# Order of transposes and score products on TensorE in the attentions of a two-block transformer kernel

## The chip, the cores and the metric

The kernel runs on one core of one Trainium2 chip. The metric is the device time of one execution, in microseconds (us), lower is better. The profiled execution is a separate one; its span is the time from its first to its last instruction.

## What is computed

The reference runs two transformer blocks on 512 tokens of width 1024, the first one together with 256 context tokens; each block has two layers. The change touches the attentions of the first block only. Layer 0 has 8 query heads that share 2 key/value heads, and layer 1 has 16 query heads that share 4. Cut to what matters:

```python
def dense_gqa_blocks(q, k, v):            # layer 0, 512 queries over 512 + 256 keys
    s = jnp.einsum('bqkgd,btkd->bkgqt', qblk, k) * scale
    p = jax.nn.softmax(s, axis=-1)
    return jnp.einsum('bkgqt,btkd->bqkgd', p, v)

def ctx_attention(q, k, v, sink=None):    # layer 0, 256 context queries over 256 keys
    ...                                   # the same three steps

def window_gqa_blocks(q, k, v, k_ctx, v_ctx, sink):   # layer 1
    # block of 128 queries: its own and the neighbouring blocks of keys (|q-k| <= 128),
    # all 256 context keys, and one sink logit per head, in one softmax
```

All data is float32. The score products use operands split into a high and a low part.

## The kernel before

The kernel is a list of stages. Each stage writes the instruction streams of TensorE, VectorE, ScalarE and GpSimd by hand, with semaphores between them, and the engines meet at the end of a stage. Four of the stages are instances of the class `Attend`: the dense attention of layer 0 (profile time 164 to 247 us), the context attention of layer 0 (250 to 271 us), and the window attention of layer 1 in two halves of the heads (1082 to 1157 us and 1159 to 1234 us). The later attentions belong to other classes (`PairAttend`, `CmpAttend`).

**Units.** The work of an `Attend` stage is cut into units: one head and one block of 128 queries. A turn `j` has U = 8 units in two batches of Z = 4 (two heads times two query blocks). The dense attention has 4 turns, so 32 units, each over six tiles of 128 keys. The context attention has 2 turns, 16 units, each over two tiles. Each window stage has 4 turns, 32 units, over four, five, five and four tiles for query blocks 0 to 3.

For each unit:

- TensorE makes the scores into PSUM (`qk`, matmuls at L2746, in the window stages masks at L2748 too).
- VectorE takes the negated maximum (`neg_max`, L1959, with a sink also L1962).
- ScalarE makes the exponentials and their sum (`exp`, L2016, with a sink also L2019).
- VectorE makes the reciprocal of the sum (`prepare`, L1972, with a sink also L1970).
- TensorE transposes the exponentials, the first half of the tiles into bank 4 (L1917, semaphore `tr_a`) and the rest into bank 5 (L1922, `tr_b`), in `turn_round`.
- VectorE copies bank 4 to SBUF (L1990, semaphore `pt_a`) and ScalarE bank 5 (L2029, `pt_b`).
- TensorE multiplies the transposed exponentials with the values. The products of a batch (L2756 spreads the reciprocals, L2760 multiplies with the values) are dealt out in four slices over the four units that follow the batch (`output`). So from unit 4 on every step holds one slice.

**Lead.** The scores are made ahead. If any unit of the stage is over four tiles, `wide` is true and `slots_qk, by_qk, by_max = 2, 2, 2`: PSUM has two slots for scores and TensorE is two units ahead. Otherwise it is four slots and three units (4, 3, 2). Both window stages and the dense one are wide; only the context attention isn't.

**Order on each engine at step u.** The order is that of the code, and each engine takes its stream in order:

- TensorE: wait for `probs_ready` of u; scores of u + `by_qk`; wait for `prepared` of u and for the copies of u - 1 (`pt_a`, `pt_b`); transposes of u; slice of values.
- VectorE: wait for the scores of u + 2, maximum of u + 2; reciprocal of u + 1; wait for `tr_a` of u, copy of bank 4; at times the finish of a batch (L2767).
- ScalarE: wait for `tr_b` of u, copy of bank 5; exponentials of u + 2.

The queries of a batch are first moved into a common tile by GpSimd (`qs`, L1878), one batch ahead of the scores that read them. In the dense stage GpSimd also computes window means (L2354 to L2368).

Of the kernel before, what the change touches and what calls it, by code (L numbers as in the profile page):

```python
# [136 lines left out]
class Stage:  # L137
# [10 lines left out]
    def tensor(self, pe):  # L148
        pass
# [1626 lines left out]
class Attend(Stage):  # L1776
# [122 lines left out]
    def tensor(self, pe):  # L1899
        k, S = self.kit, self.kit.sems  # L1900

        def qk(j, u):
            a, qi, n, i, tr = self.units[u]
            if self.queries and (u == 0 or self.units[u - 1][2] != n):
                pe.wait_ge(S["q_staged"], j * (4 * self.B) + (self.b_q + 4 * n + 4))
            self.scores(pe, self.sc(u, 1024 if self.wide else 512), j, a, qi).then_inc(S["scores_ready"], 1)

        def turn_round(j, u):
            a, qi, n, i, tr = self.units[u]
            nt = len(self.tiles(qi))  # L1910
            na = (nt + 1) // 2
            pe.wait_ge(S["prepared"], self.g(j, u, "prepared", 1))
            if tr:

                pe.wait_ge(S["pt_a"], self.gt(j, u, "pt_a"))
                for t in range(na):
                    ins = pe.transpose(k.ps[:, 4, t * P:(t + 1) * P], k.probs[:, u % 2, t * P:(t + 1) * P], k.ident[:])  # L1917
                ins.then_inc(S["tr_a"], 1)
                if nt > na:
                    pe.wait_ge(S["pt_b"], self.gt(j, u, "pt_b"))  # L1920
                    for t in range(na, nt):
                        ins = pe.transpose(k.ps[:, 5, (t - na) * P:(t - na + 1) * P], k.probs[:, u % 2, t * P:(t + 1) * P], k.ident[:])  # L1922
                    ins.then_inc(S["tr_b"], 1)

        def unit(j, u, there):

            pe.wait_ge(S["probs_ready"], self.g(j, u, "probs_ready", 1))
            if there(self.by_qk):
                qk(j + (u + self.by_qk) // self.U, (u + self.by_qk) % self.U)
            turn_round(j, u)  # L1930

        def output(j, n, i):
            if i == self.Z:
                return
            if i == 0:

                pe.wait_ge(S["pt_a"], self.gt(j, self.Z * (n + 1), "pt_a"))
                pe.wait_ge(S["pt_b"], self.gt(j, self.Z * (n + 1), "pt_b"))

                pe.wait_ge(S["o_free"], self.gb(j, n, "o_free", -1))  # L1940
            products = self.pv(pe, k.ps[:, 6 + n % 2, :], j, n)
            part = lambda i: len(products) * i // self.Z // 2 * 2 if i < self.Z else len(products)
            for product in products[part(i):part(i + 1)]:
                ins = product()
            if i == self.Z - 1:
                ins.then_inc(S["pv_ready"], 1)

        for u in range(self.by_qk):
            qk(0, u)
        self.steps(pe, unit, output)  # L1950

    def vector(self, dve, chain):
# [1258 lines left out]
```

## Time and profile before

| | us |
|---|---|
| median of 3 runs | 3268.89 (3266.16 to 3269.0) |
| span of the profiled execution | 3261.1 |
| TensorE busy | 3052.8 (94%) |
| VectorE busy | 1622.3 (50%) |
| ScalarE busy | 1042.7 (32%) |
| GpSimd busy | 1096.1 (34%) |

The profile page lists the busy time of each engine, the chain of work that ended last, and groups of instructions. "PE" is the matmul side of TensorE and "PEld" its weight loads. A transpose is a matmul with an identity and so has a weight load too. The timeline lists instructions in order with their start, duration and, in brackets, the idle time ahead of them and what ended it. The table of stretches gives the busy time of each engine between two times and the TensorE clock that was granted there (1.00 is 2.4 GHz, 0.50 is 1.2 GHz). Ends of matmuls are modelled in the profile, so distances here are taken from start to start of weight loads.

### The profile page before, as it was taken

The page shows a single profiled execution, that of the slowest core. Times are in us where ns is not written, and L with a number is a line of the kernel's source. Part 1 is how long each engine was busy: PE and PEld are TensorE (multiplying, and loading weights), DVE is VectorE, ACT ScalarE, POOL GpSimd, SP SyncE. Part 2 cuts the span into 40 slices and gives each one's busy share as a digit, 9 for nine tenths or more (in the row PEclk, how much of TensorE's full clock was granted, in tenths as well). Part 3 has the DMA queues.
Part 4 walks back from the last instruction along what each step waited for, and adds up shares of the span by engine and source line. Part 5 has one row for each costly group of instructions (what it writes and reads, how often), then busy time and mean ns, then how long its engine had stood idle before and what let it go on. Part 6 is the DMA issues. An engine that isn't in the chain of part 4 may idle for free.

```text
span 3261.1 us, 47911 instructions
## 1 busy us (share of the span) xinstructions
PE 3052.8 (94%) x17004; PEld 2460.3 (75%) x17004; DVE 1622.3 (50%) x2705; ACT 1042.7 (32%) x1850; POOL 1096.1 (34%) x634
## 2 busy tenths in 40 slices
PE   6998899999989898999989987999999999899997
PEld 4776688888878666989976755888877856688886
DVE  3466678753345664424246855433242357642423
ACT  4153411111133564322234234322232236532222
POOL 1262232323224212444434500444444401244443
PEclk8999999999999899999999998999999969999999
DMA  7302134433111002222222200232223200022222
GB/s 259 107 13 85 58 122 148 142 126 112 60 50 65 1 1 78 77 90 90 97 71 68 82 10 31 96 97 97 92 84 108 65 1 2 27 97 97 90 97 84
DMA packets 73196, 258.89 MB, mean 79 GB/s; under 512 B 9328, under 2 KB 11888, under 8 KB 70512
## 3 DMA queue, kind: packets, MB, share of 16 engines
q1 hardware_dynamic: 60256, 205.61, 19.2%
q10 hardware_dynamic: 12816, 51.65, 4.6%
q8 instruction: 76, 1.25, 0.2%
q14 instruction: 48, 0.39, 0.0%
HBM read 253.03 MB, written 2.10 MB: 78 GB/s over the span
## 4 chain that ended last, share of the span: by engine, by line
PE 85%; DVE 5%; issue 4%; ACT 2%; POOL 1%; ACTq 1%; DMA 1%; PEld 1%; POOLq 1%; SPq 0%; DVEq 0%; PEldq 0%
PE ps L852 58%; PE ps L818 7%; PE ps L2746 2%; PE ps L2760 2%; PE ps L2111 1%; DVE ps L398 1%; PE ps L2915 1%; PE ps L435 1%; PE ps L1123 1%; PE ps L1917 1%; PE ps L2979 1%; PE ps L1922 1%; ACT w_hi L638 1%; PE ps L2900 1%; POOL w_lo L776 1%
## 5 line engine op out<-in xcount | busy, mean ns | idle before, releaser
L776 POOL TENSOR_TENSOR w_lo<-w_raw,w_hi 128x1024 fp32r<-128x1024 f32 (+1 forms) x373 | 920.9, 2471 | 1748.7 <-ACT w_hi L638 1610.3
L638 ACT ACTIVATE w_hi<-w_raw 128x1024 fp32r<-128x1024 f32 (+1 forms) x373 | 386.3, 1038 | 1187.3 <-PE ps L852 980.0
L852 PE MATMUL ps<-h_hi,w_hi 128*128 128x258 f32 (+2 forms) x1824 | 327.7, 322 | 28.6 <-ACT w_hi L638 15.4
L852 PEld LDWEIGHTS ps<-h_hi,w_hi 128*128 128x128 f32 x1824 | 269.7, 191 | 64.3 <-ACT w_hi L638 17.4
L852 PE MATMUL ps<-h_lo,w_hi 128*128 128x258 f32 (+2 forms) x1824 | 316.9, 316 | 0.0
L852 PE MATMUL ps<-h_hi,w_lo 128*128 128x258 f32 (+2 forms) x1824 | 316.1, 315 | 0.0
L852 PEld LDWEIGHTS ps<-h_lo,w_hi 128*128 128x128 f32 x1824 | 268.1, 190 | 23.3
L852 PEld LDWEIGHTS ps<-h_hi,w_lo 128*128 128x128 f32 x1824 | 267.3, 190 | 23.8
L940 DVE CAST act_hi<-f_t 128x512 f32 (+1 forms) x88 | 167.5, 1904 | 12.6
L852 PE MATMUL ps<-hb_hi,w_hi 128*128 128x512 f32 x672 | 166.8, 390 | 1.8 <-issue 1.8
L852 PE MATMUL ps<-act_hi,w_hi 128*128 128x512 f32 (+1 forms) x660 | 154.9, 376 | 14.3 <-ACT w_hi L638 13.8
L852 PE MATMUL ps<-hb_lo,w_hi 128*128 128x512 f32 x672 | 166.0, 389 | 0.0
L852 PE MATMUL ps<-hb_hi,w_lo 128*128 128x512 f32 x672 | 166.0, 389 | 0.0
L852 PE MATMUL ps<-act_lo,w_hi 128*128 128x512 f32 (+1 forms) x660 | 151.0, 369 | 0.0
L852 PE MATMUL ps<-act_hi,w_lo 128*128 128x512 f32 (+1 forms) x660 | 150.1, 368 | 0.0
L852 PEld LDWEIGHTS ps<-hb_hi,w_hi 128*128 128x128 f32 x672 | 125.7, 188 | 29.9 <-issue 4.0
L852 PE MATMUL ps<-ha_hi,w_hi 128*128 128x512 f32 x472 | 136.3, 433 | 12.7 <-ACT w_hi L638 7.9
L852 PEld LDWEIGHTS ps<-act_hi,w_hi 128*128 128x128 f32 x660 | 116.8, 191 | 40.9 <-issue 11.4
L852 PEld LDWEIGHTS ps<-hb_lo,w_hi 128*128 128x128 f32 x672 | 126.2, 188 | 26.2
L852 PEld LDWEIGHTS ps<-hb_hi,w_lo 128*128 128x128 f32 x672 | 126.2, 188 | 26.2
L675 DVE TENSOR_TENSOR x<-ps,x 128x512 f32 (+1 forms) x64 | 44.3, 692 | 196.8 <-PE ps L852 167.3
L852 PEld LDWEIGHTS ps<-act_lo,w_hi 128*128 128x128 f32 x660 | 117.1, 190 | 21.2
(358 smaller groups left out, 4989.1 us busy)
## 6 DMA issues: line engine op xcount, KB each, us to landing
w_raw<-in_ffn_in SPq DMA_DIRECT2D x176, 512.0 KB, 3.4
mod_row<-in_w_mod_rows ACTq DMA_DIRECT2D x64, 512.0 KB, 4.3
w_raw<-in_ffn_out SPq DMA_DIRECT2D x64, 512.0 KB, 3.4
w_raw<-in_ev_in SPq DMA_DIRECT2D x26, 512.0 KB, 3.5
w_raw<-in_ffn_out SPq DMA_DIRECT2D x32, 384.0 KB, 3.0
w_raw<-in_od_in SPq DMA_DIRECT2D x21, 512.0 KB, 3.4
mod_ring<-in_w_mod SPq DMA_DIRECT2D x8, 1024.0 KB, 14.3
wide_ring<-in_w_mod_wide ACTq DMA_DIRECT2D x8, 1024.0 KB, 4.8
```

The costliest lines, as they stand in the source:

```text
L398: dve.scalar_tensor_tensor(flat(k.ps[:, 6:8]), k.mod_row[:, s, q], 1.0, (k.c_x, k.c_c)[j][:], ALU.mult, ALU.mult, accum_out=k.modv[:, tile ...
L435: ins = pe.matmul(k.ps[:, bank + g, 0:t1 - t0], k.ones[:], squares[:, t0:t1], start=start, stop=stop, skip_group_check=True)
L638: act.activation(k.w_hi[:, s, 0:self.KT * P], k.w_raw[:, s, 0:self.KT * P], ACT.Copy).then_inc(k.sems["w_hi_ready"], 1)
L675: ins = eng.tensor_tensor(dst, src, dst, ALU.add)
L776: ins = pool.tensor_tensor(k.w_lo[:, s, 0:self.KT * P], k.w_raw[:, s, 0:self.KT * P], k.w_hi[:, s, 0:self.KT * P].bitcast(F32), ALU.subtract)
L818: ins = pe.matmul(k.ps[:, self.step * s + g, 0:t1 - t0], w[:, s, c * P:(c + 1) * P], h[:, c, t0:t1], start=(e not in begun), stop=(left[e] ...
L852: ins = pe.matmul(k.ps[:, self.step * s + g, 0:t1 - t0], w[:, s, c * P:(c + 1) * P], h[:, c, t0:t1], start=(n == 0), stop=(n == len(parts) ...
L940: chain.mark(dve.tensor_copy(k.act_hi[:, at, :T], k.f_t[:, :T].unsqueeze(1)))
L1123: pe.matmul(self.bank(n), self.tiles[n].get("rot", self.rot), self.src(n), start=True, stop=True).then_inc(self.kit.sems["rot_mm"], 1)
L1917: ins = pe.transpose(k.ps[:, 4, t * P:(t + 1) * P], k.probs[:, u % 2, t * P:(t + 1) * P], k.ident[:])
L2746: ins = pe.matmul(s[:, c:c + width], k.qs[:, a, q0:q0 + P], keys[:, part, t0:t0 + width], start=(part == 0), stop=(part == 1 and not masks ...
L2760: return made + [lambda i=i, a=a, slot=slot, t=t, c0=c0, c1=c1: pe.matmul(o[64 * a:64 * a + 64, c0:c1], v(a, t), pt[:, n % 2, a, slot, c0: ...
```

## The change

At each step TensorE now makes the transposes of unit u first, and the scores of unit u + `by_qk` behind them. Nothing is added or removed, and no other engine's stream changes. The waits of `turn_round` (for `prepared` of u, `pt_a` and `pt_b` of u - 1) now stand ahead of the scores.

```diff
@@ -1925,9 +1925,9 @@
         def unit(j, u, there):
 
             pe.wait_ge(S["probs_ready"], self.g(j, u, "probs_ready", 1))
+            turn_round(j, u)
             if there(self.by_qk):
                 qk(j + (u + self.by_qk) // self.U, (u + self.by_qk) % self.U)
-            turn_round(j, u)
```

## Rows read from the trace of the kernel before

**Rows 1.** The page: its first line.
```profile
span 3261.1 us, 47911 instructions
```

**Rows 2.** Stretches: a turn of each layer, the first scores, an attention of block two.
```profile
core 0: us, PE busy (x) PEld busy (x) DVE busy (x) ACT busy (x) POOL busy (x), PEclk, DMA share, GB/s
188.30:208.00 19.70, 19.70 (x147) 14.14 (x145) 12.52 (x27) 11.52 (x27) 11.59 (x20) 1.00 0.00 1
...
1115.60:1133.00 17.40, 17.36 (x139) 12.05 (x137) 13.05 (x43) 11.70 (x35) 4.86 (x11) 1.00 0.00 0
...
168.00:170.00 2.00, 1.66 (x6) 1.47 (x7) 0.17 (x1) 1.17 (x4) 0.00 (x0) 0.50 0.00 0
...
1960.00:2008.00 48.00, 36.60 (x216) 25.32 (x216) 33.59 (x89) 24.17 (x80) 0.00 (x0) 0.86 0.00 1
```

**Rows 3.** Timeline of one step of the dense attention (layer 0), clock 1.00.
```profile
183.54 0.76 PEld L2746 LDWEIGHTS ps<-keys,qs 128*128 128x128 f32 x4 [0.39 <-issue]
...
184.25 0.36 PEld L1917 LDWEIGHTS ps<-ident,probs 128*128 128x128 f32 x3
...
184.56 0.96 DVE L1959 TENSOR_REDUCE nm<-ps 128x1 f32<-128x768 f32 x1 [1.09 <-PE ps L2746]
...
185.10 0.63 PEld L2760 LDWEIGHTS ps<-pt,v_tok 128*64 128x64 f32 x8 [0.17 <-issue]
...
185.50 0.54 DVE L1990 COPY pt<-ps 128x384 f32<-128x384 f32 x1
...
186.12 0.76 PEld L2746 LDWEIGHTS ps<-keys,qs 128*128 128x128 f32 x4 [0.39 <-issue]
```

**Rows 4.** Timeline of the dense attention before its first values.
```profile
173.15 0.54 DVE L1990 COPY pt<-ps 128x384 f32<-128x384 f32 x1
...
173.81 0.31 PEld L1917 LDWEIGHTS ps<-ident,probs 128*128 128x128 f32 x3 [0.33 <-issue]
...
174.41 0.76 PEld L2746 LDWEIGHTS ps<-keys,qs 128*128 128x128 f32 x4
```

**Rows 5.** Timeline of the dense attention's first step, clock 0.50.
```profile
168.34 1.35 PEld L2746 LDWEIGHTS ps<-keys,qs 128*128 128x128 f32 x4 [2.59 <-ACT probs L2016]
...
169.63 0.59 PEld L1917 LDWEIGHTS ps<-ident,probs 128*128 128x128 f32 x3
...
170.02 0.96 DVE L1959 TENSOR_REDUCE nm<-ps 128x1 f32<-128x768 f32 x1 [1.54 <-PE ps L2746]
...
170.85 1.11 PEld L2746 LDWEIGHTS ps<-keys,qs 128*128 128x128 f32 x4
```

**Rows 6.** Timeline of weight loads: last scores of layer 0, third and last of layer 1.
```profile
237.52 0.76 PEld L2746 LDWEIGHTS ps<-keys,qs 128*128 128x128 f32 x4 [0.17 <-issue]
...
1085.92 1.36 PEld L2746 LDWEIGHTS ps<-keys,qs 128*128 128x128 f32 x6 [1.24 <-ACT sink_exp L2019]
...
1148.05 0.30 PEld L2746 LDWEIGHTS ps<-keys,qs 128*128 128x128 f32 x2 [0.17 <-issue]
```

**Rows 7.** Timeline of a five-tile and a four-tile step of the window attention.
```profile
1109.29 0.76 PEld L2746 LDWEIGHTS ps<-keys,qs 128*128 128x128 f32 x4 [0.39 <-issue]
...
1110.35 0.82 DVE L1959 TENSOR_REDUCE nm<-ps 128x1 f32<-128x640 f32 x1 [0.78 <-PE ps L2748]
...
1111.55 0.54 DVE L1990 COPY pt<-ps 128x384 f32<-128x384 f32 x1
...
1115.60 0.54 PEld L2746 LDWEIGHTS ps<-keys,qs 128*128 128x128 f32 x4 [0.39 <-POOL qs L1878]
...
1116.45 0.69 DVE L1959 TENSOR_REDUCE nm<-ps 128x1 f32<-128x512 f32 x1 [0.20 <-PE ps L2748]
...
1117.63 0.41 DVE L1990 COPY pt<-ps 128x256 f32<-128x256 f32 x1
```

**Rows 8.** Timeline of the context attention: a maximum with no wait ahead of it.
```profile
264.97 0.41 DVE L1959 TENSOR_REDUCE nm<-ps 128x1 f32<-128x256 f32 x1
```

**Rows 9.** The line L1922: who waited for its transposes.
```profile
  ACT pt L2029: 76.3, 110
```

## The prediction

> **What bounds the kernel now.** I read the page first (span 3261.1 us [rows 1]), then the table of stretches over the four attentions that the change touches, then the timeline of single steps. The reader should see in the stretches that TensorE has no gap in a turn in mid-stage: it is busy for 19.70 of 19.70 us in layer 0 and for 17.36 of 17.40 us in layer 1, at clock 1.00, while VectorE and ScalarE are busy for about two thirds [rows 2]. So these stages are bound by TensorE, and what another engine waits for costs nothing. The timeline of one step [rows 3] shows how the engines follow each other. Scores start at 183.54, transposes at 184.25, values at 185.10 and the next scores at 186.12, so such a step takes 2.58 us. VectorE starts the maximum at 184.56, with TensorE's scores as its releaser, and its copy of the transposes only at 185.50, behind that maximum. The transposes that the copy reads were made long before that. The lead of two units hides this: while VectorE works through the maximum and the copy, TensorE has values and the next scores to do.
>
> **The change, part by part.** It removes and adds no instruction. It moves the scores of unit u + `by_qk` behind the transposes of u, and with them it moves the scores behind two waits: for the reciprocal of u and for the copies of u - 1. Behind these waits are queued, on TensorE, the scores and the slice of values. Who waits for the scores is VectorE's maximum of u + 2, and behind that maximum, in VectorE's own queue, stand the reciprocal of u + 1 and the copy of u. The transposes of u + 1 wait for exactly that copy. In the three wide stages this closes a ring in which nothing overlaps: scores of u + 2, maximum of u + 2, copy of u, transposes of u + 1, scores of u + 3. Its length is the new period of a unit.
>
> **The ring in layer 0.** From the start of the scores to the maximum: 184.56 - 183.54 = 1.02 us. From the maximum to the copy: 185.50 - 184.56 = 0.94. The copy: 0.54 [rows 3]. From the end of a copy to the transposes that waited for it: 173.81 - (173.15 + 0.54) = 0.12. Six transposes up to the next scores: 174.41 - 173.81 = 0.60 [rows 4]. The sum is 3.22 us a unit. TensorE's slice of values (186.12 - 185.10 = 1.02 [rows 3]) lies in the ring's gap, after the scores (0.71) and before the transposes, with 3.22 - 0.71 - 1.02 - 0.60 = 0.89 us to spare, so it costs nothing. Today the average of a turn is 19.70 / 8 = 2.46 us a unit [rows 2].
>
> **The ring in layer 1.** Half of the units have five tiles, half have four. Five: scores to maximum 1.06, maximum to copy 1.20, copy 0.54 [rows 7], handover 0.12, and five transposes at 0.10 each, 0.50 [rows 4]; sum 3.42. Four: 0.85 + 1.18 + 0.41 [rows 7] + 0.12 + 0.40 [rows 4] = 2.96. Four-tile units whose copy is of three tiles lie a tenth above this and some five-tile units a tenth below; the mean is 3.19 us, against 17.4 / 8 = 2.17 today [rows 2].
>
> **The clock.** At the first scores of a stage the granted clock is 0.50, the 1.2 GHz level, after an idle stretch; it is so in the 2 us from 168 [rows 2]. There the way from scores to maximum takes 170.02 - 168.34 = 1.68 us and the six transposes 170.85 - 169.63 = 1.22 [rows 5]. The ring is then longer by 0.66 + 0.62 = 1.28 us: 4.50 in layer 0. Today TensorE works with few gaps from 168.3 on and is at full clock some 4 us later. In the new order the first units have no slice of values, so TensorE works in only (1.35 + 1.22) of 4.50 us, 57%. I see no row in which the clock rose at that share, so I take the low clock until the slices of values fill the gap: the four intervals up to unit 6, and one more. Bounds: 0 and 5 such intervals in each stage, and more below as a rival.
>
> **The sum.** Between the third scores of a stage (unit 2, the first inside a step) and the last (unit 31) lie 29 intervals.
> - Dense attention: 5 x 4.50 + 24 x 3.22 = 99.8 us. Today it is 237.52 - 168.34 = 69.2 [rows 5, 6]. The first transposes now also stand ahead of the third scores: 1.22 us and some 0.3 for the reciprocal and the handover, 1.5. Together +32.1.
> - Window attention, one half: 29 x 3.19 + 5 x 1.28 = 98.9, plus 1.2 for the first transposes (four instead of six), less 1148.05 - 1085.92 = 62.1 [rows 6]. Together +38.0. The other half runs the same code at the same sizes: another +38.0.
> - Context attention: three units ahead, four slots. The maximum of u + 2 needs scores that were issued a step earlier, and it starts without a wait [rows 8]. The ring isn't closed, and transposes and scores only change places. I take 0, with bounds of -2 and +2 us (16 units at a tenth of a us, the size of a handover [rows 4]).
> - The ends of the stages: after the last scores the transposes of unit 30 wait for the same copy as today, 2.62 us behind the scores by the ring, and 2.6 today. Nothing.
> - Covers: GpSimd has to move the queries of a batch within a batch's time, and its window means run beside. It is busy for 11.6 of 19.7 us in layer 0 [rows 2]; a longer batch gives it more room. No transfer is moved, since TensorE's stream holds none, and the weights of the next product wait for the stage's end anyhow.
>
> The sum is 32.1 + 76.0 + 0 = 108 us. On the profiled span it makes 3261.1 + 108 = 3369; the median of the runs is 7.8 us above that span, so I say 3268.9 + 108 = **3377 us**, 3.3% slower. With no interval at the low clock it would be 15 x 1.28 = 19 less: 3358. If each handover were also 0.1 us shorter than I read, 87 intervals take off 9 more: 3349.
>
> **Rivals.**
> - **The clock falls in mid-stage.** TensorE will be busy for 2.46 / 3.22 = 76% of a turn in layer 0 and for 68% in layer 1, in place of all of it. A stage with such a share exists: in the differential attention of the second block TensorE is busy for 36.60 of 48 us (76%), and the mean clock is 0.86 [rows 2], so 28% of that time was at the low level. Against it: the idle pieces there are unequal, and here they would be even, about 1 us in each period. At 28% of the other 72 intervals the price is 20 x 1.28 = 26 us: 3403. At half of them, 46 us: 3423. The Trainium skill (TensorE: Matmul & The Clock Gate, Part 4) says that transposes don't count as activity for the clock the way other matmuls do. By that the low level would come more easily in these stages than TensorE's busy share suggests; no row here shows it by itself, as transposes are always mixed with products.
> - **The full clock comes at once.** Then the first intervals cost 3.22 and not 4.50: 3358 us, as above. For it: layer 1 starts its second half while the clock is still high. Against it: it falls soon after.
> - **Not slower.** The transposes come earlier, so ScalarE's copies, which wait for them for 76.3 us in 110 places [rows 9], and the exponentials behind them start earlier. If the maximum of u + 2 didn't have to wait for scores that stand behind the transposes, which is so when the lead is three units, the ring would be open and the step would stay TensorE's sum. It decides at a lead of more than two: in the wide stages it is two. If it held there, the time would be 3269, or at best the few gaps of the first steps less, some 4 us: 3265.
> - **It doesn't do what it says.** TensorE could start the scores past the waiting transposes, and the order would be the old one: 3269. The waits stand in TensorE's stream ahead of the scores, and today's transposes start 0.12 us behind the copy they wait for, with the work queued behind them held too [rows 4]. The Trainium skill (TensorE: Matmul & The Clock Gate, Part 2) says that only weight loads are pulled ahead while the matmuls stay in program order, and that the queues of VectorE and ScalarE are strictly in order. The trace agrees: the copy at 185.50 stands behind the maximum although its input was long there [rows 3].
>
> **How the numbers follow.** The forecast (the ring, the clock low only in the first intervals): 0.60. The clock also falls in mid-stage: 0.28. The full clock from the start: 0.09. Not slower, of either kind: 0.03. The likeliest gives 3377 us. For 8 in 10 I take the range from 3350 (the full clock from the start, handovers a little shorter) to 3412 (past the 3403 of a clock like the differential attention's). A measurement of this kernel can tell about 0.2%, 6.5 us, from no change. Faster by more than that needs more gaps of TensorE than there are: 0.01. Within it: 0.02. Slower: 0.97.
>
> **What the profile after would show.** Right: in the wide stages the scores start every 3.2 us (layer 0) and every 3.0 to 3.4 us (layer 1), the transposes at L1917 have VectorE's copy (L1990) as releaser in nearly every step, TensorE has a gap of about 1 us ahead of them, and the context attention has kept its length. The stage of layer 0 is about 32 us longer, each of layer 1 about 38 us, and all that follows is only shifted. Wrong: if the gap ahead of the transposes is missing or its releaser is ScalarE, the ring is another. If the table of stretches shows a clock under 1.00 in mid-stage, the first rival has come in. If the context attention moved by more than 2 us, its bound was wrong.

## The result and the profile after

| | before | after |
|---|---|---|
| median, us | 3267.5 (3263.5 to 3269.0, 4 runs) | 3376.4 (3361.1 to 3381.3, 4 runs) |
| span of the profiled execution | 3261.1 | 3379.5 |
| mean granted clock of the span | 0.962 | 0.949 |
| TensorE busy | 3052.8 | 3079.8 |
| VectorE busy | 1622.3 | 1623.7 |
| ScalarE busy | 1042.7 | 1048.1 |

The ratio is 1.0333, with a 95% interval of 1.0304 to 1.0362: the change costs 109 us by the medians and 118.4 us between the two profiled spans. The profiled execution is the slowest of the four, and in these four the time follows the clock: 3381.3 and 3378.9 us at 0.949, 3373.9 at 0.951, 3361.1 at 0.958. From the page of after:

```profile
PE 3079.8 (91%) x17004; PEld 2483.1 (73%) x17004; DVE 1623.7 (48%) x2705; ACT 1048.1 (31%) x1850; POOL 1096.8 (32%) x634
```

The busy times of VectorE, ScalarE and GpSimd are nearly what they were. The added time is waiting, and some of it is TensorE at its low clock. The timeline of one step of the dense attention after the change, which answers to [rows 3] (start, duration, instruction, idle time ahead of it and what ended it):

```profile
204.63 0.76 PEld L2746 LDWEIGHTS ps<-keys,qs 128*128 128x128 f32 x4
...
205.53 0.63 PEld L2760 LDWEIGHTS ps<-pt,v_tok 128*64 128x64 f32 x8
205.64 0.96 DVE L1959 TENSOR_REDUCE nm<-ps 128x1 f32<-128x768 f32 x1 [1.39 <-PE ps L2746]
...
206.58 0.54 DVE L1990 COPY pt<-ps 128x384 f32<-128x384 f32 x1
...
207.24 0.31 PEld L1917 LDWEIGHTS ps<-ident,probs 128*128 128x128 f32 x3 [1.08 <-issue]
207.27 0.52 PE L1917 MATMUL ps<-ident,probs 128*128 128x128 f32 x3 [0.65 <-DVE pt L1990]
...
207.84 0.76 PEld L2746 LDWEIGHTS ps<-keys,qs 128*128 128x128 f32 x4
```

This is the ring, link by link: scores to maximum 1.01, maximum to copy 0.94, the copy 0.54, copy to transposes 0.12, transposes to the next scores 0.60; 207.84 - 204.63 = 3.21 us. VectorE sits idle for 1.39 us ahead of its maximum, and TensorE now for about 1 us ahead of its transposes. The slice of values (205.53) lies in the gap and costs nothing. The same in a five-tile step of the window attention, which answers to the upper half of [rows 7]:

```profile
1158.19 0.76 PEld L2746 LDWEIGHTS ps<-keys,qs 128*128 128x128 f32 x4
...
1159.26 0.82 DVE L1959 TENSOR_REDUCE nm<-ps 128x1 f32<-128x640 f32 x1 [1.68 <-PE ps L2748]
...
1160.46 0.54 DVE L1990 COPY pt<-ps 128x384 f32<-128x384 f32 x1
...
1161.14 0.52 PE L1917 MATMUL ps<-ident,probs 128*128 128x128 f32 x3 [0.91 <-DVE pt L1990]
...
1161.61 0.76 PEld L2746 LDWEIGHTS ps<-keys,qs 128*128 128x128 f32 x4
```

The next scores start at 1161.61, so the period is 3.42 us. The line L1917 (transposes) over the whole run says who held TensorE:

```profile
L1917 PE MATMUL ps<-ident,probs x272: 272/299/476, 169.0 to 1340.9; 128*128 128x128 f32 x136
its engine sat idle before it (us, times) until:
  DVE pt L1990: 116.7, 107
  issue: 107.2, 87
```

VectorE's copy stands first, 107 times. The same line in the kernel before:

```profile
  DVE pt L1990: 3.8, 13
```

The 107.2 us put down to "issue" are the weight loads' side of TensorE; where both are shown, as at 207.24 and 207.27 above, it is the same wait, so the two don't add up. The stretches (columns as in [rows 2]) show the rest:

```profile
184.00:188.00 4.00, 2.33 (x10) 1.88 (x10) 1.48 (x3) 1.46 (x3) 0.26 (x1) 0.50 0.00 0
188.00:192.00 4.00, 3.04 (x21) 2.38 (x20) 1.48 (x3) 1.48 (x3) 0.00 (x0) 0.79 0.00 0
...
205.00:230.00 25.00, 19.10 (x142) 13.51 (x141) 12.53 (x26) 12.36 (x26) 11.60 (x20) 1.00 0.00 1
...
1138.00:1142.00 4.00, 2.92 (x14) 1.91 (x12) 1.54 (x5) 1.35 (x4) 0.00 (x0) 0.50 0.00 0
1142.00:1146.00 4.00, 3.50 (x19) 2.51 (x17) 1.62 (x5) 1.34 (x4) 2.42 (x5) 0.50 0.01 4
1146.00:1150.00 4.00, 4.00 (x23) 2.53 (x24) 1.74 (x6) 1.34 (x4) 0.00 (x0) 0.64 0.00 0
...
1284.00:1288.00 4.00, 3.50 (x17) 2.10 (x16) 1.62 (x5) 1.29 (x5) 1.59 (x4) 0.50 0.00 0
```

TensorE, busy for 19.70 of 19.70 us before [rows 2], is busy for 19.10 of 25.00. In the dense attention it works at 1.2 GHz up to some 188 us, in the window attention's first half, which begins at 1114, up to some 1148. In the second half it does so up to some 1260 and again around 1286, in mid-stage.

**Where the 118.4 us of the span are.** I timed each wide stage from the third scores to the last, start to start of their weight loads (the context attention from the first to the last), and took the same 29 intervals at their mid-stage lengths for the part that is there at full clock. What remains I put down to the low clock; the granted clock of the stretches bears that out, but for 0.4 us.

| | before | 29 intervals at full clock | what remains | transposes ahead of the third scores | added |
|---|---|---|---|---|---|
| dense | 69.2 | 92.6 | 5.8 | 1.3 | 30.5 |
| window, half 1 | 62.1 | 92.3 | 8.1 | 1.1 | 39.4 |
| window, half 2 | 62.7 | 92.3 | 10.1 | 1.1 | 40.8 |
| context | 15.5 | | | | 0.1 |

Together that is 110.8 us: 83.2 of the ring, 23.6 of the low clock, 0.4 of one slow instruction, 3.5 of the first transposes, 0.1 of the context attention. The slow instruction stands in the first window half, at 1198.16 and full clock: one L1962 on VectorE took 0.58 us where its median is 0.16, while GpSimd copied keys beside it (L2840), and the interval was 3.35 us where it is 2.93 in another turn. The end of the window stage moved by 1345.6 - 1234.1 = 111.5, the 0.7 us more lying outside the timed parts. The other 6.9 us came after it, where nothing was changed. The stretches from that point on, before and after:

```profile
1234.10:2011.20 777.10, 724.15 (x4138) 592.64 (x4138) 390.56 (x678) 247.29 (x398) 268.97 (x118) 0.97 0.22 70
2011.20:3261.10 1249.90, 1193.06 (x6002) 944.51 (x6002) 524.22 (x798) 398.32 (x711) 461.76 (x219) 0.96 0.24 76
```

```profile
1345.60:2126.80 781.20, 728.28 (x4138) 595.48 (x4138) 390.64 (x678) 247.03 (x398) 268.94 (x118) 0.96 0.21 69
2126.80:3379.50 1252.70, 1195.53 (x6002) 947.38 (x6002) 524.30 (x798) 398.75 (x711) 462.13 (x219) 0.96 0.23 76
```

The instruction counts are equal, VectorE and ScalarE are busy for the same time, and TensorE for 4.1 and 2.5 us longer, with the clock at 0.96 and not 0.97 in the first pair. These two stretches are 4.1 and 2.8 us longer. With the same instructions that points to the clock; why it was lower in code that hadn't changed, no run was made to tell.

### The profile page after: what moved, and what is told of

The parts are those of the page before. It is cut to its first block, busy times and chain, and to the rows that moved or that the text cites. A ratio compares the mean times of both kernels' runs of the same rounds, so it can differ in the third digit from the quotient of the medians.

```text
span 3379.5 us, 47923 instructions
## 1 busy us (share of the span) xinstructions
PE 3079.8 (91%) x17004; PEld 2483.1 (73%) x17004; DVE 1623.7 (48%) x2705; ACT 1048.1 (31%) x1850; POOL 1096.8 (32%) x634
## 4 chain that ended last, share of the span: by engine, by line
PE 80%; DVE 8%; issue 5%; ACT 2%; POOL 1%; ACTq 1%; PEld 1%; DMA 1%; POOLq 1%; DVEq 1%; SPq 0%; PEldq 0%
PE ps L852 55%; PE ps L818 6%; PE ps L2746 2%; PE ps L1917 2%; DVE nm L1959 2%; PE ps L2111 1%; DVE ps L398 1%; PE ps L2915 1%; DVE pt L1990 1%; PE ps L435 1%; PE ps L1123 1%; PE ps L2979 1%; PE ps L1922 1%; ACT w_hi L638 1%; PEld ps L852 1%
## 5 line engine op out<-in xcount | busy, mean ns | idle before, releaser
L852 PEld LDWEIGHTS ps<-h_hi,w_lo 128*128 128x128 f32 x1824 | 267.0, 190 | 23.4
L1959 DVE TENSOR_REDUCE nm<-ps 128x1 f32<-128x768 f32 (+3 forms) x112 | 85.8, 767 | 175.7 <-PE ps L2748 112.1
L1917 PE MATMUL ps<-ident,probs 128*128 128x128 f32 x272 | 60.1, 323 | 101.2 <-DVE pt L1990 94.1
```

The source lines that it names most:

```text
L852: ins = pe.matmul(k.ps[:, self.step * s + g, 0:t1 - t0], w[:, s, c * P:(c + 1) * P], h[:, c, t0:t1], start=(n == 0), stop=(n == len(parts) ...
L1959: ins = dve.tensor_reduce(k.nm[:, u % 4, 0:1], self.sc(u, n), AX.X, ALU.max, negate=True)
```

## The experiments

The theory is the ring: a lead of two units, and scores queued on TensorE behind waits that VectorE can only meet after it has had those scores. The rivals are an order that costs by itself (transposes ahead of scores), a single wait as the cause, another engine, and the clock. Each kernel is the changed one, or the kernel before, with the edit shown; it was timed in turn with the kernel before on one chip, and the ratios stand against that. The groups of runs were on different chips, so across groups the ratios compare better than the microseconds.

**Only the context attention changed.** `wide` is false there alone.

```diff
-            turn_round(j, u)
+            first = not self.wide
+            if first:
+                turn_round(j, u)
             if there(self.by_qk):
                 qk(j + (u + self.by_qk) // self.U, (u + self.by_qk) % self.U)
+            if not first:
+                turn_round(j, u)
```

> The new order in the context attention alone (three units ahead); the three wide stages keep the old order. The theory of the ring (scores of u+2, maximum, copy of u, transposes of u+1, next scores, nothing overlapping, and only where the lead is two units) expects the time of before, 3268 us, within 2 us. The rival, that a step costs more wherever transposes stand ahead of the scores, expects some 16 x 0.7 = 11 us more.

Measured 3266.0 us, ratio 0.9998 (0.9989 to 1.0008). The new order by itself costs nothing where the lead is three units. The theory's number held, and transposes ahead of scores is no price in itself.

**Only the dense attention changed.** The edit is the same with another choice:

```diff
-            first = not self.wide
+            first = self.wide and not self.sink
```

> The new order in the dense attention of layer 0 alone. The ring expects +32 us, 3300 us, with the scores 3.2 us apart in that stage. If the cost lay mainly in the window stages and their sinks and masks, it would be under 20 us.

Measured 3292.6 us, ratio 1.0085 (1.0068 to 1.0102), so +26.7 where 32 was expected. The intervals in mid-stage are 3.21 and 3.15 us, as in the changed kernel; only two, of 4.46 and 3.94, were at the low clock here. The ring's 23.4 us are there, and what is missing is low clock. In the same attention the changed kernel has five such intervals, and the run below with the moved wait has six.

**The waits moved, the transposes left behind the scores.** This parts the waits from the six transposes that the change also puts between two scores.

```diff
             pe.wait_ge(S["probs_ready"], self.g(j, u, "probs_ready", 1))
-            turn_round(j, u)
+            pe.wait_ge(S["prepared"], self.g(j, u, "prepared", 1))
+            pe.wait_ge(S["pt_a"], self.gt(j, u, "pt_a"))
+            pe.wait_ge(S["pt_b"], self.gt(j, u, "pt_b"))
             if there(self.by_qk):
                 qk(...)
+            turn_round(j, u)
```

> The old order of the work on TensorE, scores first, but the waits for the reciprocal of u and for the copies of u-1 stand ahead of the scores. The ring expects a shorter ring without the transposes in it: dense 1.02 + 0.94 + 0.54 + 0.12 = 2.62 us against 2.46 today (+5 us), window 3.19 - 0.45 = 2.74 against 2.17 (58 intervals, +33), and 5 to 10 us for the low clock at the start of the stages: about 3310 us. The rival, that the time of the transposes ahead of the scores is what costs and the waits are met anyway, expects 3268.

Measured 3334.4 us, ratio 1.0211 (1.0194 to 1.0228): +68.5, well over the 42 expected, so this one missed in size. The timeline of a dense step:

```profile
220.22 0.76 PEld L2749 LDWEIGHTS ps<-keys,qs 128*128 128x128 f32 x4 [0.54 <-issue]
221.23 0.96 DVE L1962 TENSOR_REDUCE nm<-ps 128x1 f32<-128x768 f32 x1 [1.23 <-PE ps L2749]
222.17 0.54 DVE L1993 COPY pt<-ps 128x384 f32<-128x384 f32 x1
...
222.93 0.76 PEld L2749 LDWEIGHTS ps<-keys,qs 128*128 128x128 f32 x4 [0.53 <-issue]
```

The period is 2.71 us, not 2.62: from the end of the copy to these scores it takes 222.93 - 222.71 = 0.22, where the transposes follow a copy in 0.12 [rows 4]. The rest of the miss lies mostly in the window halves, where a turn takes 22.6 us, 2.83 a unit where 2.74 was expected, with six intervals each at low clock (3.06 to 3.87 us), and in the context attention, which took 22.0 us in place of 15.5. There a wait on the copies of u - 1 stands ahead of the scores, and the transposes that the copies of u need stand behind them: a second ring, which the change itself doesn't have. Not all of the 6.5 us are that ring's, as the clock was at 0.50 up to 276 there, 16 us into the stage. So the waits alone make most of the loss, and what the transposes in between add is 3.21 - 2.71 = 0.50 us a dense unit, which is their 0.60 less the 0.10 that the handover is longer here.

**Scores between the two halves of the transposes.**

```diff
-        def turn_round(j, u):
+        def turn_round(j, u, there):
             ...                      # first half, tr_a
+                if there(self.by_qk):
+                    qk(j + (u + self.by_qk) // self.U, (u + self.by_qk) % self.U)
             ...                      # second half, tr_b
```

> The new order, but the scores stand between the two halves of the transposes: behind those that VectorE copies, ahead of those that ScalarE copies. The ring expects each interval to be shorter by the second half, 0.33 us in the dense and 0.22 us in the window stages: 29 x 0.33 + 58 x 0.22 = 22 us less than the new order, and some 5 less at the low clock, about 3350 us. If the cost were the exponentials that come late behind ScalarE's copy, it would stay at 3376 or rise.

Measured 3346.0 us, ratio 1.0247 (1.0229 to 1.0264). The timeline of a dense step:

```profile
201.06 0.76 PEld L2746 LDWEIGHTS ps<-keys,qs 128*128 128x128 f32 x4
...
203.66 0.31 PEld L1917 LDWEIGHTS ps<-ident,probs 128*128 128x128 f32 x3 [0.75 <-issue]
203.93 0.76 PEld L2746 LDWEIGHTS ps<-keys,qs 128*128 128x128 f32 x4
```

The period is 2.87 us. Three transposes stand in the ring and three outside it, and the period fell by 0.34. What stands between the wait and the scores counts in full; what stands behind the scores doesn't.

**The maximum computed twice, in the old order and in the new.** It lengthens one link of the assumed ring on VectorE: the second maximum starts 0.99 us behind the first.

```diff
+            chain.link(dve.tensor_reduce(k.nm[:, u % 4, 0:1], self.sc(u, n), AX.X, ALU.max, negate=True))
             ...                      # the maximum as it was
```

In the old order:

> The kernel before, with each maximum in the four attentions computed twice on VectorE, one behind the other (0.96 us more in the dense stage, 0.69 to 0.82 in the window stages, each with some 0.1 for the wait between them). In the old order it should partly hide under TensorE's work: VectorE's own time per unit rises to 2.75 us in the dense stage (2.46 today) and to about 2.6 in the window stages (2.17 today). About +40 us, 3307.

Measured 3305.3 us, ratio 1.0119 (1.0103 to 1.0134), +41. In the new order:

> The changed kernel, with the same doubled maximum. The ring expects the whole of it in every interval: 30 x 1.06 + 60 x 0.85 = 83 us and 4 in the context attention, on top of the new order's 3376: about 3463 us. If the new order's cost had no maximum in it (transposes, copies and exponentials alone), the doubled maximum would cost what it costs in the old order, some 40 us: 3416 us or less, as VectorE has more room now.

Measured 3477.3 us, ratio 1.0647 (1.0631 to 1.0664), which is 101 us above the changed kernel, where 87 were expected. The timeline of a dense step in the new order:

```profile
213.99 0.76 PEld L2747 LDWEIGHTS ps<-keys,qs 128*128 128x128 f32 x4
...
214.99 0.96 DVE L1959 TENSOR_REDUCE nm<-ps 128x1 f32<-128x768 f32 x1 [1.39 <-PE ps L2747]
215.98 0.96 DVE L1960 TENSOR_REDUCE nm<-ps 128x1 f32<-128x768 f32 x1
216.92 0.54 DVE L1991 COPY pt<-ps 128x384 f32<-128x384 f32 x1
...
217.61 0.52 PE L1917 MATMUL ps<-ident,probs 128*128 128x128 f32 x3 [1.65 <-DVE pt L1991]
...
218.19 0.76 PEld L2747 LDWEIGHTS ps<-keys,qs 128*128 128x128 f32 x4
```

The period is 4.20, 0.99 us above 3.21: the added instruction comes back in full in the period, and VectorE's wait ahead of its maximum is still 1.39. The same edit cost less than half as much in the old order. So VectorE's queue is part of the path in the new order. Not all of the 101 us are the ring. The steps at full clock are 0.99 us longer in the dense attention and some 0.8 in the window attention (4.27 for 3.42 at five tiles), which makes about 75 us by my estimate. Of the rest some 17 us lie in the intervals of the same stages, and there the clock fell again and again in mid-stage of the window attention:

```profile
1186.00:1282.00 96.00, 60.35 (x375) 42.26 (x375) 52.75 (x139) 32.55 (x95) 11.28 (x22) 0.79 0.00 0
```

Here the clock that falls in mid-stage, the first rival of the prediction, is real: mean 0.79 in this stretch of the first half, where the changed kernel kept 1.00 once it was up.

**The copy ahead of the maximum on VectorE, in the new order.** Now the copy of u doesn't stand behind the maximum of u + 2.

```diff
             ...                      # VectorE, step u
-            if there(self.by_max):
-                neg_max(...)
-            if there(1):
-                prepare(...)
             ...                      # wait for tr_a of u, copy of bank 4
+            if there(self.by_max):
+                neg_max(...)
+            if there(1):
+                prepare(...)
```

> The changed kernel, with only VectorE's order edited (copy of u, maximum of u+2, reciprocal of u+1); TensorE waits for the reciprocal ahead of the transposes as in the changed kernel. The ring then closes through the reciprocal, which still stands behind the maximum, and is shorter by the copy: dense 2.75 us, window 2.75 on average. Expected: 29 x 0.29 + 58 x 0.58 = 42 us over before and some 8 for the clock: about 3315 us. If the reciprocal's wait didn't matter it would be 3256, as with the opened ring.

Measured 3330.9 us, ratio 1.0200 (1.0176 to 1.0223). The dense step is 2.71 us, and 2.87 in two of eight, 2.75 on average; a turn of the window attention takes 22.25 us, 2.78 a unit (25.30 in the changed kernel). The loss isn't gone, because another ring takes over, through the reciprocal (expected at a period of 2.75). The timeline names it:

```profile
204.58 0.76 PEld L2746 LDWEIGHTS ps<-keys,qs 128*128 128x128 f32 x4
...
205.58 0.96 DVE L1959 TENSOR_REDUCE nm<-ps 128x1 f32<-128x768 f32 x1 [0.46 <-PE ps L2746]
...
206.85 0.54 PE L1917 MATMUL ps<-ident,probs 128*128 128x128 f32 x3 [0.72 <-DVE rinv L1972]
```

The 3315 expected were missed by 16 us. In the trace the intervals of the three wide stages are 61 us longer in sum, where 50 were expected (six in each window half are at the low clock, 3.33 to 4.15 us), 4.5 us come ahead of the third scores and 3 in the context attention; both of these the sum had left out.

**The wait for the reciprocal moved to where it is used.** The spreading of a batch's reciprocals needs them; the transposes don't.

```diff
-            pe.wait_ge(S["prepared"], self.g(j, u, "prepared", 1))      # in turn_round
+                pe.wait_ge(S["prepared"], self.g(j, self.Z * (n + 1), "prepared"))   # in output, first slice
```

> The changed kernel, with only the wait for the reciprocals moved, from the transposes to the slices of values; VectorE's order is untouched, so its copy still stands behind the maximum. The ring expects no change: 3376 us, within the spread of its runs (3361 to 3381). If the reciprocal were the link that counts, it would fall towards 3315 or below.

Measured 3373.1 us, ratio 1.0347 (1.0312 to 1.0381), the changed kernel's time; its intervals are 3.21 in the dense attention, and 3.4 at five tiles. This wait is not what binds as long as the copy stands behind the maximum.

**Both edits together, new order.**

> TensorE's new order, and the ring opened elsewhere: VectorE copies the transposes of u first, then takes the maximum of u+2, then the reciprocal of u+1, and TensorE waits for the reciprocals only ahead of a batch's slices of values. Nothing is left out. The ring expects that the whole loss goes: within 5 us of before, 3261 to 3271. If the transposes ahead of the scores cost by themselves, or if ScalarE is next in the ring (its copy, then the exponentials), the time stays above 3300 us.

Measured **3255.5 us** (3253.0 to 3261.4, 8 runs), ratio 0.9976 (0.9966 to 0.9987). All of the loss is gone, and 8 us of the time before with it (3263.8 in this group), more than expected. The timeline of a dense step:

```profile
201.53 0.56 DVE L1986 COPY pt<-ps 128x384 f32<-128x384 f32 x1 [0.46 <-PE ps L1916]
201.55 0.76 PEld L2746 LDWEIGHTS ps<-keys,qs 128*128 128x128 f32 x4
...
202.44 0.63 PEld L2760 LDWEIGHTS ps<-pt,v_tok 128*64 128x64 f32 x8
202.55 0.96 DVE L1959 TENSOR_REDUCE nm<-ps 128x1 f32<-128x768 f32 x1 [0.46 <-PE ps L2746]
...
203.45 0.31 PEld L1916 LDWEIGHTS ps<-ident,probs 128*128 128x128 f32 x3 [0.38 <-issue]
...
204.06 0.76 PEld L2746 LDWEIGHTS ps<-keys,qs 128*128 128x128 f32 x4
```

The copy at 201.53 follows the transposes of its own unit, a whole step ahead of the transposes that wait for it. A stretch of its dense attention and the line of the transposes:

```profile
185.00:215.00 30.00, 30.00 (x225) 21.82 (x225) 20.37 (x41) 17.97 (x42) 17.25 (x31) 1.00 0.00 1
```

```profile
  issue: 21.6, 75
  ACT sink_exp L2019: 15.7, 29
...
  DVE pt L1986: 0.6, 1
```

TensorE is busy for 30.00 of 30.00 us again, and the copy ends its idle time once, for 0.6 us, where it was 107 times and 116.7 us. The exponentials are now named more often (15.7 us, 29 times), on the weight-load side while matmuls still run in mid-stage. A turn of the window attention takes 16.44 us (17.38 before).

**Both edits together, old order.**

> TensorE's old order with the same edits on VectorE's side as the run with the opened ring. VectorE's order isn't on the path in the old order once TensorE is busy all the time, so the expectation is the time of before, with a few us to win in the first units of each stage, where TensorE has gaps: 3258 to 3268 us.

Measured 3267.4 us, ratio 1.0011 (1.0002 to 1.0020). With TensorE's old order the edits on VectorE's side are worth nothing. The gain needs both.

**Filler matmuls in the gap, new order.** Products whose result nobody reads, to see whether the clock at a stage's start depends on what TensorE does there.

```diff
             # in turn_round, ahead of its waits
+            if self.wide:
+                pe.wait_ge(S["pt_b"], self.gt(j, u, "pt_b"))
+                for _ in range(14 if isinstance(j, int) and j == 0 and u < 4 else 8):
+                    pe.matmul(k.ps[:, 5, 0:128], k.ident_b, k.causal, start=True, stop=True, skip_group_check=True)
```

> The changed kernel, with small bf16 matmuls without use put into TensorE's gap of the wide stages, ahead of the wait for VectorE's copy: 8 a step (about 0.6 us), 14 in the first four steps of a stage. They lie in the ring's gap of 0.9 to 1.9 us. The ring's part of the cost stays. If the clock's part is what the profile after shows (5 intervals at the low clock in the dense stage, 8 and some 13 in the window stages, at 1.28 us each, 33 us), most of it goes: about 3350 us. If the clock stays low all the same, or its part is small, the time stays at 3376 or rises.

Measured 3362.1 us (3358.7 to 3364.4), ratio 1.0299 (1.0282 to 1.0316): by the medians 14 us less than the changed kernel, with more work, and 20 less from span to span (3359.5). The intervals of the two ratios overlap (the changed kernel's begins at 1.0304), so the time alone doesn't settle it; the trace does. The stretches at the start of the dense attention:

```profile
168.00:172.00 4.00, 3.17 (x21) 3.09 (x22) 0.17 (x1) 1.84 (x5) 0.00 (x0) 0.50 0.01 4
172.00:176.00 4.00, 3.13 (x28) 2.72 (x26) 1.48 (x3) 1.79 (x4) 0.00 (x0) 0.91 0.00 0
```

The clock rises in the second stretch of four, where in the changed kernel it is at 0.50 until 188. Of the dense attention's 29 intervals one is longer than 3.21 us, with 3.84, and each window half has one long one at its start (3.98 and 3.52, for 3.20 in a later turn). The period in mid-stage stayed at 3.20 us: the fillers lie in the gap, beside the ring. The 33 us expected of it was more than there was to take, as the changed kernel's own profile has 23.6 us of low clock in these stages, and the fillers lengthen the first step of each stage by about 1 us.

## Why the prediction was right, and where its terms were off

- **The bound before.** TensorE without a gap, the other engines with a third to spare: with the old order TensorE was idle for almost nothing in mid-stage, and the gap that opened in it is where the new time went. The second maximum in the old order (+41 us) shows how small VectorE's spare is: with 0.99 us more a unit it is busy for 32.32 of 35.00 us in mid-stage of the dense attention (190 to 225) and becomes a bound itself.
- **The ring and its links.** 3.21 us forecast as 3.22 in the dense attention; a turn of the window attention 25.30 us, 3.16 a unit, forecast as 3.19. Four runs change one link each and the period follows in the dense attention: less six transposes 2.71, less three 2.87, a second maximum 4.20, the copy ahead of the maximum 2.75. The kernel with both edits, which opens it, takes the whole loss away.
- **What doesn't cost.** The context attention kept its length (0.1 us, bounds were 2), in the changed kernel and alone. The values in the gap and the stages' ends cost nothing that the trace shows, and beside GpSimd's work VectorE lost 0.4 us once.
- **The first transposes.** 3.5 us in three stages, forecast as 3.9.
- **The clock at the start of a stage: mis-sized.** The step "the four intervals up to unit 6, and one more" held in the dense attention (four intervals of 4.46 us, forecast as 4.50, and one of 3.88) and not in the window attention, where it was seven in each half. They cost 5.8, 7.7 and 7.2 us, together 20.7, where the sum had 15 x 1.28 = 19; in the window halves there were more of them, but one cost 1.0 to 1.1 us on average and not 1.28. Why one more wasn't enough there the rows don't tell. With values in its gap TensorE was busy for 2.92 of 4.00 us from 1138 and for 3.50 from 1142, and the clock stayed at 0.50; it rose from 1146 on, with 4.00 of 4.00. In the dense attention it rose in a stretch with 3.04 of 4.00 (188 to 192).
- **The rival of a clock that falls in mid-stage** came in, but small: it fell twice in the second window half, around 1286 and near 1312, for 2.9 us of longer intervals, against 26 in the rival's sum. Its premise, that the differential attention's mean clock of 0.86 carries over to a turn with even gaps of 1 us, didn't hold in this execution: the long stretch in mid-stage of the dense attention was at 1.00. With the doubled maximum and longer gaps it did come in, at 0.79 in the window attention. So that it stayed small here was not something that the prediction's reasons secured.
- **The full clock at once** didn't come by itself; the filler run shows that it can be brought nearer. The Trainium skill (TensorE: Matmul & The Clock Gate, Part 4) says that transposes don't count as activity for the clock as other matmuls do. No run here shows it: the filler run's ordinary products came with a clock that rose earlier, but they also raised the busy time, and no run puts transposes in their place.
- **Outside the changed stages** the forecast had nothing, and the profiled execution lost 6.9 us there, which the rows above point to the clock for. The agreement of 3377 with 3376.4 is in part luck, as two errors cancel. The span grew by 118.4 us where 108 was forecast, 10 too few, and the forecast set the median 7.8 us above its span while it lies 3.1 below the profiled one (3379.5), 11 too many. The sum of the changed stages is the fairer measure: 108 against 110.8.

## What to carry to other kernels

When a stream of an in-order engine is reordered, follow each wait that now stands ahead of prefetch work: if the engine that meets it has queued that work behind the prefetch's result, the lead is gone and the period is the length of the ring, which can be summed link by link from a step of the trace. A lead of three units hid here what a lead of two did not. And the remedy is on the other engine: the order of its queue (the copy ahead of the maximum) together with waits placed where the value is used turned a loss of 3.3% into a gain of 0.2%. No experiment here changed the lead itself in a wide stage; that it decides rests on the context attention, which differs in size too, and on the runs that open the ring.

## What the runs showed of the hardware

- With gaps in TensorE's work the low clock can last: in the first window half more than 30 us at 1.2 GHz, with TensorE busy for 3.50 of 4.00 us in one of the stretches. Once up, it stayed up in the dense attention at 19.10 of 25.00. With the doubled maximum it fell in mid-stage of the window attention, TensorE being busy for 60.35 of 96.00 us, to a mean of 0.79. More work (the fillers) made the stages shorter.
- The spread between executions grew with it: 5.5 us among four runs of the kernel before, 20.3 among four of the changed one.
- A wait of TensorE on VectorE's copy ended 0.12 us behind it for transposes and 0.22 us behind it for score products with an operand in two parts.
- The kernel with both edits gained more than the ring explains. Its window turns take 16.44 us against 17.38 with TensorE busy throughout in both; the idle piece of 0.39 us that [rows 3] show at the weight loads ahead of the scores now stands ahead of the transposes (0.38 at 203.45), while the one of 0.17 us ahead of the values is gone (202.44). Whether that makes the difference is open. In its profiled execution (3259.3 us of span, the second slowest of its runs) the end of the window stage came 10.8 us earlier than before, and 9.0 of these were lost again after it, in unchanged code:

```profile
1223.30:2005.60 782.30, 729.86 (x4138) 596.13 (x4138) 390.45 (x678) 247.11 (x398) 269.09 (x118) 0.96 0.20 69
2005.60:3259.30 1253.70, 1196.50 (x6002) 947.99 (x6002) 524.15 (x798) 398.57 (x711) 462.09 (x219) 0.95 0.22 76
```

Here too the same instructions take longer at a lower mean clock, 5.2 and 3.8 us longer than in the kernel before. What moves the clock there is the next thing to find out.
